# Order of work in a layer step with experts: up-projection panels, narrow columns and the expert loop

## What was changed

Four edits. (1) The two up-projection panels of each half change places in the list of panels, so that `w_up_b`, used first, is loaded first. (2) `abt` and `lr` are made after `qb0`, `qb1`; `kb0` goes ahead of `gk0`, `kb1` stays behind `nrm7`; ACT copies `lr` after `qb0`, `qb1`. (3) DVE takes the four `bB` tiles ahead of the work on the four `gB` tiles. (4) The loop takes gate/up of both experts of a pair, then both downs; the scatter of the previous pair goes between the four pieces of the first gate/up, with other banks, and `turn_gates` turns into bank 0.

```diff
+QUAD_ORDER = [(2 * h + x, c) for h in range(2) for cs in (range(GU), range(GU, CHUNKS)) for x in range(2) for c in cs]
...
-    o += ["ab"] + [f"nrm{t}" for t in range(4)] + ["abt", "lr", "qb0", "qb1", "gk0", "gk1"]
-    o += [f"nrm{t}" for t in range(4, 8)] + ["kb0", "kb1", "z0", "z1", "z2"]
+    o += ["ab"] + [f"nrm{t}" for t in range(4)] + ["qb0", "qb1", "abt", "lr", "kb0", "gk0", "gk1"]
+    o += [f"nrm{t}" for t in range(4, 8)] + ["kb1", "z0", "z1", "z2"]
...
-        SC = [7, 6, 5, 0, 1]
+        SC, SC_END = [7, 6, 5, 4, 7], [7, 6, 5, 4, 0]
...
-            ups = [w[0][:, 512 * f:512 * f + 512].rearrange("(k p) n -> p k n", p=128) for w in (w_up_a, w_up_b)]
+            ups = [w[0][:, 512 * f:512 * f + 512].rearrange("(k p) n -> p k n", p=128) for w in (w_up_b, w_up_a)]
...
-            ups = [f"ua{4 * f + 3}", f"ub{4 * f + 3}"]
+            ups = [f"ub{4 * f + 3}", f"ua{4 * f + 3}"]
...
-            g = CHUNKS * e + c
+            g = QUAD_ORDER.index((e, c))
...
+            def key_rows(t):
+                panel_in(P_KB)
+                done(fm(f"kb{t}", P_KB, 128 * t, hT), f"kb{t}")
+            key_rows(0)
...
-            panel_in(P_KB)
-            for t in range(2):
-                done(fm(f"kb{t}", P_KB, 128 * t, hT), f"kb{t}")
+            key_rows(1)
...
-                for i, (nm, q, src) in enumerate((("ub", p + 1, oB), ("ua", p, oA))):
+                for i, (nm, q, src) in enumerate((("ub", p, oB), ("ua", p + 1, oA))):
...
-                gate_up(0, 2 * h, i)
-                pe.wait_ge(yt_done, n * 2 + 1)
-                pe.wait_ge(gtr_done, n + 1)
-                scatter(0)
+                gate_up(0, 2 * h, i, scatters)
                 pe.wait_ge(pre_done[0], n * 2 + 1)
                 turn_pre(0)
-                scatter(1)
                 pe.wait_ge(pre_done[1], n * 2 + 1)
                 turn_pre(1)
-                for j in range(2, 5):
-                    scatter(j)
-                pe.wait_ge(hm_ready, n * 2 + 1)
-                for c in range(GU, CHUNKS):
-                    down_chunk(0, 2 * h, i, c)
+                gate_up(1, 2 * h + 1, i)
                 pe.wait_ge(acc_done, n * 5 + 5)
-                gate_up(1, 2 * h + 1, i)
...
-                pe.wait_ge(hm_ready, n * 2 + 2)
-                down_chunk(1, 2 * h + 1, i, GU)
-                down_chunk(1, 2 * h + 1, i, GU + 1)
+                for x in range(2):
+                    pe.wait_ge(hm_ready, n * 2 + (x + 1))
+                    for c in range(GU, CHUNKS):
+                        down_chunk(x, 2 * h + x, i, c)
...
             for h in range(HEADS):
+                o = full(dve, f"bB{h}")
+                step(TTo(qkv[:, 8 + h, :], o[:, 0:TOK], qkv[:, 8 + h, :], ALU.mult))
+                free(TTo(oA[:, h, :], o[:, 0:TOK], qkv[:, 4 + h, :], ALU.mult), f"bB{h}")
+            for h in range(HEADS):
                 freed(dve, f"gB{h}")
```

## The program it belongs to

```python
h = _rms(x, norm1_w);  p = h @ w_in            # qkv, z, alpha, beta, q_b, k_b, v_b, g_b, gk_lr, two gates
gk = (gk_lr @ gla_gk_up + gla_gk_b)            # rank 16, the narrow columns
...
merged = sigmoid(gate_a) * (o_a @ w_up_a) + sigmoid(gate_b) * (o_b @ w_up_b)
x = x + merged @ w_o
...
def expert_block(args):                        # per expert, on the tokens routed to it
    gu = xblk @ w_gate_up[e] + b_gate_up[e]
    gate = jnp.minimum(gu[..., :D_FF], LIMIT); up = jnp.clip(gu[..., D_FF:], -LIMIT, LIMIT)
    hmid = (up + 1.0) * (gate * jax.nn.sigmoid(ALPHA * gate))
    return hmid @ w_down[e] + b_down[e]
```

## The kernel as it stood

| | before |
|---|---|
| median of 3 runs | 1347.23 us (1344.75 to 1347.30) |
| the profiled execution | 1344.53 us, of which the span of the trace is 1342.8 us |
| mean granted TensorE clock | 0.993 of 2.4 GHz |
| PE busy | 1270.3 us (95%) |
| DVE, ACT, POOL busy | 434.4 (32%), 265.1 (20%), 33.2 (2%) us |
| moved by DMA | 447.76 MB, mean 333 GB/s over the span |
| idle of PE ended by expert weights (L670) | 34.2 us |
| idle of PE ended by an up-projection panel (L617) | 8.0 us |

### Its profile

How to read it: one execution, slowest core, us unless ns; L and a number is a source line. 1 busy time by engine, 2 the same in 40 slices (tenths; PEclk the granted TensorE clock), 3 DMA queues, 4 the chain that set the end, 5 groups by cost and what they waited for, 6 DMA issues and landing times.

```text
span 1342.8 us, 16404 instructions
## 1 busy us (share of the span) xinstructions
PE 1270.3 (95%) x6334; PEld 644.0 (48%) x6334; DVE 434.4 (32%) x813; ACT 265.1 (20%) x497; POOL 33.2 (2%) x76
## 2 busy tenths in 40 slices
PE   7999999997999999999999999999999999999996
PEld 6767687665554434434344343433434343343433
DVE  3535765570135122321232212123221212322123
ACT  3375442220031101111011110101111010111102
POOL 6000000010000000000000000000000000000000
PEclk9999999998999999999999999999999999999999
DMA  9622300247578999999999999999999999999993
GB/s 271 190 85 78 94 32 1 86 118 266 210 257 363 422 428 428 428 429 429 429 429 428 429 428 429 429 428 429 429 428 428 429 429 429 429 429 429 427 428 156
DMA packets 61885, 447.76 MB, mean 333 GB/s; under 512 B 7637, under 2 KB 30249, under 8 KB 37276
## 3 DMA queue, kind: packets, MB, share of 16 engines
q1 hardware_dynamic: 59836, 440.34, 79.8%
q0 software_dynamic: 2016, 6.99, 1.7%
HBM read 442.30 MB, written 5.02 MB: 333 GB/s over the span
## 4 chain that ended last, share of the span: by engine, by line
PE 66%; DMA 29%; DVE 3%; issue 1%; ACT 1%; DVEq 0%; SPq 0%; ACTq 0%
PE bank L670 31%; DMA ring<-in_w_gate_up_dram 28%; PE bank L617 15%; PE bank L1101 7%; PE bank L1032 2%; PE bank L1197 1%; DMA ring<-in_w_up_b_dram 1%; PE bank L684 1%; PE bank L889 1%; PE bank L901 1%; PE bank L897 1%; PE bank L1176 1%; PE bank L632 1%; DVE qkgb L2023 1%; PE bank L1169 1%
## 5 line engine op out<-in xcount | busy, mean ns | idle before, releaser
L670 PE MATMUL bank<-ring,zgb 128*64 128x512 f32 x2560 | 563.4, 594 | 42.5 <-DMA ring<-in_w_gate_up_dram 34.2
L670 PEld LDWEIGHTS bank<-ring,zgb 128*64 128x64 f32 x2560 | 180.2, 137 | 422.4 <-issue 339.2
L2014 DVE COPY zgb<-bank 128x512 f32<-128x512 f32 x32 | 22.1, 692 | 602.4 <-PE bank L670 602.4
L617 PE MATMUL bank<-hTb,ring 128*128 128x320 f32 x640 | 178.3, 437 | 1.1 <-DVE hTb L1609 0.8
L617 PEld LDWEIGHTS bank<-hTb,ring 128*128 128x128 f32 x640 | 121.4, 191 | 53.4 <-issue 5.4
L670 PE MATMUL bank<-ring,oABb 128*64 128x512 f32 x512 | 113.4, 595 | 0.0
L1539 ACT COPY zgb<-bank 128x512 f32<-128x512 f32 x32 | 18.8, 586 | 427.2 <-PE bank L670 427.2
L1101 PEld LDWEIGHTS bank<-oABb,h2b 128*128 128x128 f32 (+1 forms) x768 | 88.7, 196 | 13.0 <-issue 13.0
L1101 PE MATMUL bank<-oABb,h2b 128*128 128x128 f32 (+1 forms) x768 | 94.1, 284 | 0.0
L1549 ACT COPY hTb<-bank 64x512 f32<-64x512 f32 x64 | 37.1, 580 | 251.4 <-PE bank L670 250.3
L1176 PE MATMUL bank<-hTb 128*128 128x512 f32 x136 | 68.2, 606 | 0.0
(11 more groups left out here) (385 smaller groups left out, 851.2 us busy)
## 6 DMA issues: line engine op xcount, KB each, us to landing
ring<-in_w_gate_up_dram SPq DMA_DIRECT2D x128, 2048.0 KB, 30.5
ring<-in_w_down_dram SPq DMA_DIRECT2D x64, 2048.0 KB, 35.3
ring<-in_w_in_dram SPq DMA_DIRECT2D x22, 1024.0 KB, 5.5
ring<-in_w_o_dram SPq DMA_DIRECT2D x4, 1024.0 KB, 10.4
ring<-in_w_up_a_dram SPq DMA_DIRECT2D x2, 1024.0 KB, 5.0
ring<-in_w_up_b_dram SPq DMA_DIRECT2D x2, 1024.0 KB, 10.8
out_dram<-ring POOLq DMA_DIRECT2D x1, 2048.0 KB, 12.9
xbuf<-in_x_prompt_dram SPq DMA_DIRECT2D x2, 512.0 KB, 3.9
```

The costliest lines, as they stand in the source:

```text
L617: mm = pe.matmul(o[0:m, 0:TOK], w[:, k, c0:c0 + m], rhs[:, k, :], start=(k == 0), stop=(k == kk - 1))
L670: mm = pe.matmul(o[64 * f:64 * f + 64, 0:width], lhs, w[f] if isinstance(w, list) else w[:, width * f:width * f + width], start=start, sto ...
L2014: link(V.tensor_copy(pre[:, 1, :], bank[PRE[1]][:, :]), pre_done[1], n * 2 + (x + 1))
```

## Timing with the edit

About level: a run takes 0.36% more time than it did.

| | before | after |
|---|---|---|
| median | 1346.07 us (6 runs, 1344.17 to 1347.30) | 1350.36 us (6 runs, 1349.21 to 1351.65) |
| ratio | | 1.0036, 95% interval 1.0024 to 1.0048 |
| profiled execution, its span | 1344.53, 1342.8 us | 1350.02, 1348.3 us |
| mean granted TensorE clock | 0.993 | 0.991 |
| idle of PE ended by expert weights | 34.2 us | 21.9 us |

The change is slower by 4.8 us (0.36%, interval 0.24 to 0.48%). The forecast was +1.9, within what a measurement tells from no change; the time lies in its range, on the slower side of that bound. The medians differ by 4.3 us and the two spans by 5.5, and along the spans the terms can be followed one by one.

What follows compares the result with a forecast made beforehand. Expert-piece DMA sets the end from about 440 us, PE ahead of the loop. Terms +8.9 - 1.3 - 4.4 + 1.5 - 2.8 = +1.9 us on the 1347.2 median gave 1349.1 us, range 1342.5 to 1352.5.

Steps and rivals of the forecast that it cites:

- half clock behind the wait: Mixer, behind PE's wait ahead of `z0`: TensorE clock at 0.50 costs +2.3 us, between 0 and 2.3.
- end of the loop: Behind the last gate/up piece: it comes 9.8 us earlier, four downs follow instead of two; -2.8 us.
- the root: Mixer and loop: PE stops ahead of `z0`, late pairs stay 58.7 us, loop starts within 5 us of 414.7.
- term 1: Narrow columns in the mixer: `z0` waits for ACT's copy of `kb0`, +6.6 us, then +2.3 for the clock.
- term 2: GLA rows: DVE copies `bB` ahead of `gB`, removing PE's whole 1.27 us wait; -1.3 us.
- term 4: Loop's start: scatter tiles between pieces and a later ninth load open holes in the stream; +1.5 us.
- term 3: Up-projection panels, second half: `w_up_a` is late instead of `w_up_b`, lands 16.5 us after issue, PE waits 3.6; -4.4 us.
- The last rival: Mixer: narrow columns do not stop PE at `z0`, -2.6 instead of +8.9; total 1337.6 us, chance 0.05.
- The store's rival: Late panel: landing tied to the end of POOL's 2 MB store, panels give -2.2; total 1351.3 us, chance 0.25.
- The sharing rival: Late panel: shares bandwidth from its issue, lands near 305.4, panels give -10.3; total 1343.2 us, chance 0.20.

Runs made afterwards that it cites:

- narrow_undone: The change with the order of the narrow columns, `kb0` and ACT's copy of `lr` put back as before: 1337.66 us, ratio 0.9959 to the kernel before.
- kb0_early: The change with ACT's copy of `kb0` moved up right behind `lr`, ahead of `gk0`: 1335.76 us, ratio 0.9942 to the kernel before.
- kb0_behind: The change with `kb0` back behind `nrm7` on PE, narrow tiles still behind `qb0`, `qb1`: 1335.21 us, ratio 0.9931 to the kernel before.
- panels_alone: The kernel before with only the up-projection panels swapped, `w_up_b` loaded ahead of `w_up_a`: 1340.12 us, ratio 0.9975.
- Edit 3: The swap of the up-projection panels, item (1) in the change's list; alone on the kernel before: 1340.12 us, ratio 0.9975.
- loop_alone: The kernel before with only the change's loop, its whole diff behind the mixer: 1344.34 us, ratio 1.0006.

## Looking back

### Why the prediction came out as it did

| term | forecast | traces |
|---|---|---|
| 1, `z0` waits for the copy of `kb0` | +6.6 | +6.8 |
| 1, half clock behind the wait | +2.3 | +3.0 |
| 2, `bB` ahead of `gB` | -1.3 | -0.8, and +1.6 of clock at `g0` |
| 3, panels | -4.4 | -4.6 |
| 4, start of the loop | +1.5 | +2.5 |
| 5, end of the loop | -2.8 | -2.9 |
| sum | +1.9 | +5.5 by the spans (the rounded rows give 5.6) |

That the median came out at 1350.36 us, 1.3 from the 1349.1 foretold, is in part luck: the sum was added to a median of three runs, 1347.23, where six runs give 1346.07. As a change it is +4.8 us against +1.9, and all terms but 3 and 5 erred to the same side.

**Right:** the root. The wait ahead of `z0`, its releaser and its end (103.5 foretold, 103.72 found), the panel's wait (3.6 and 4.09), the unmoved 58.7 us of the pairs (58.74; the earlier trace rows gives 58.72 where the prediction wrote 58.73) and the end of the loop came as worked out; the loop starts at 417.46, within the 5 us of 414.7 that were allowed, and three experiments (`narrow_undone`, `kb0_early`, `kb0_behind`) show that the place of one copy decides term 1: with it moved, or its need removed, 10 to 14 us come back. Reading the bank eight places on, and then the list of the engine that empties it, gave this.

**Wrong: term 2,** "I take it all, since the copies come some 4 us sooner". A wait shorter on one engine ends at the next one: ACT's copies were 0.8 us behind DVE's. I had looked for who was late, not for who was second. The trace of before could have told: ACT's copies for L793 stood ready without idle only because PE had waited 1.27 for DVE.

**Mis-sized: term 4,** 1.5 us net against the 2.5 found. I took the scatter pair at 1.80 and a piece at 3.43; PE's rows have a piece and its pair 5.50 apart (417.46 to 422.96), so the second and third load come 0.6 behind the end of the one before, not 0.3. That is 0.6 of the 1.0; the hole ahead of the ninth came as foretold (1.4 for 1.3), and where the rest arose is not shown.

**Right by two misses: term 3.** The wait for `w_up_a` was 0.5 us longer than forecast, and the clock behind it cost 1.6 us (3.77 from 321.42 to 325.19, for 2.17) where I had charged 2.3. That the two nearly cancel, -4.6 for -4.4, is luck.

**Mis-sized: the clock,** 3.0 for 2.3: I took the price from the wait of the earlier trace rows, where 2.3 us lost at half speed mean 4.6 us at the low level after PE set in. Behind `z0` the level came back only between 108 and 110 us, some 6 us after. On the other side of this term I counted the 10.57 of the earlier trace rows as gained for good; it is in two of the five profiles that keep that order.

**Not foreseen: the fall at `g0`,** 1.6 us. It shows in two of eleven profiles, the change and `panels_alone`. Edit 3 is what these two share, and it moves nothing ahead of the first up-projection panel, issued at 177 us and so behind `g0`; six others that have it do not show the fall. In the change it makes up much of the gap to the forecast. How often it falls in the other runs, and so how much of the 4.8 us it is, stays open. The mean clocks speak for most of them: five of the six runs, the profiled one among them, have 0.991, and the sixth, with 0.993, is the quickest (1349.21 us); but a mean does not say where the clock fell.

**The rivals.** The last rival went with the 9.99 us in which PE did stop. The store's rival would have the panel's first packets follow the store, more than 6 us behind the panel's issue; in the change, issued at 304.44, they fall in 309 to 310 us, at most 5.6 behind. The store was issued 10.54 us later in the change, the panel 8.39, and the landing still took 16.94 us (16.5 before): tied to the issue, mostly. The sharing rival failed in time, for the panel does not move from its issue; but its rule fits the transfer once it has begun. Packets by queue in `kb0_early` (q0 is POOL's, q1 SP's; packets, MB, share of the engines), the panel issued at 289.91, from 293 to 294 us:

```profile
q0 software_dynamic: 59, 0.24, 96.7%
```

From 296 to 298 us:

```profile
q0 software_dynamic: 92, 0.35, 69.6%
q1 hardware_dynamic: 97, 0.20, 28.6%
```

For over 4 us behind the issue nothing of SP's moves; then the queues go packet for packet, 97 to 92. The Trainium skill (DMA: Bandwidth & Descriptors, section Queues, rings and completion order) has each engine take turns between queues by packets, and from 296 us on the trace agrees. But POOL's packets carry 3.8 KB here and SP's 2.1, so SP gets 29% of the engines. I had read the whole 16.5 us as one delay counted from the issue. It is a late start of 4 to 5 us and then a third of the bandwidth, as long as POOL has stores left. The experiments show that the stores are the cause; why the start is late beside them is not shown.

### What to carry to other kernels

When tiles take PSUM banks in rotation, moving one tile moves the bank wait of another, eight places on: look up which engine empties that bank, and where the copy stands in its written list, since a tile that is ready 17 us early still waits behind everything written ahead of it. When a load on the critical path lands late, list what else is in flight before reordering the loads; here moving three stores that nothing waits for brought 11 us, and the reordering 3. Before counting a removed wait in full, find which engine is second to last.

### What the runs showed of the hardware that was not expected

- A 1 MB panel on SP's queue landed 4.9 to 5.6 us behind its issue with POOL's queue empty, 9.3 with 1.6 MB of POOL's loads issued up to its own issue, 16.8 with 3.1 MB of stores as well. Its first packets came within 2 us on idle engines (issued 270.32, first in 271 to 272 us) and after 4 to 5 us while POOL's 2 MB store was in flight; behind the small loads alone they came as those ran out (issued 290.45, first in 294 to 295; issued 299.11, first in 300 to 301).
- The clock fell at `g0` in `panels_alone` with PE idle only 0.28 us just ahead; PE was busy 1.73 of the 2 us in which `g0` began, as it was in `loop_alone`, `narrow_undone` and `kb0_early`, where it held 1.00. What decides is not in these rows.
